# Three layer norms: the division by the deviation moved to the read-out of the next projection, the bias carried by a padding column, the means taken tile by tile

**Profile.** The page is one execution under the profiler, slowest core; times in us unless marked ns, Lnnn a source line. Parts: engine busy times, 40 slices in busy tenths (PEclk is TensorE's granted clock), DMA queues, the critical chain, the costliest instruction groups (busy, mean ns, idle before and its releaser), DMA issues.

```text
span 3166.4 us, 41955 instructions
## 1 busy us (share of the span) xinstructions
PE 2960.9 (94%) x16857; PEld 2750.0 (87%) x16857; DVE 1271.9 (40%) x2170; ACT 517.1 (16%) x891; POOL 661.2 (21%) x358
## 2 busy tenths in 40 slices
PE   7978778999998989999999999888899999999996
PEld 7978645777887979999999998788799999999994
DVE  3998024445755052222222223871332222222224
ACT  3011023222334040000000000420130000000002
POOL 3321000000000202332323321222123223332220
PEclk9987887566989999999999999989999999999998
DMA  4115540000001101111111110111111111111101
GB/s 147 55 33 155 118 146 27 1 1 1 1 1 41 59 19 41 47 46 46 41 45 46 40 46 27 40 41 34 34 34 47 40 40 40 53 44 42 46 13 57
DMA packets 82867, 145.21 MB, mean 46 GB/s; under 512 B 26382, under 2 KB 54286, under 8 KB 82446
## 3 DMA queue, kind: packets, MB, share of 16 engines
q1 hardware_dynamic: 60126, 129.68, 13.5%
q10 hardware_dynamic: 22640, 14.16, 1.5%
HBM read 134.88 MB, written 13.07 MB: 47 GB/s over the span
## 4 chain that ended last, share of the span: by engine, by line
PE 83%; DVE 10%; ACT 2%; issue 2%; DMA 1%; SPq 1%; DVEq 0%; ACTq 0%
PE PS L500 21%; PE PS L504 21%; PE PS L505 21%; PE PS L798 5%; PE PS L739 2%; DVE CA L1269 2%; PE PS L774 1%; PE PS L740 1%; PE PS L741 1%; DVE Y L1430 1%; PE PS L613 1%; PE PS L566 1%; DVE XL L1439 1%; PE PS L604 1%; PE PS L782 1%
## 5 line engine op out<-in xcount | busy, mean ns | idle before, releaser
L500 PE MATMUL PS<-XH,WH 128*128 128x364 f32 x3192 | 1057.9, 331 | 63.0 <-ACTq L963 16.8
L504 PE MATMUL PS<-XH,WL 128*128 128x364 f32 x3192 | 1057.4, 331 | 0.0
L505 PE MATMUL PS<-XL,WH 128*128 128x364 f32 x3192 | 1054.1, 330 | 0.0
L485 POOL CAST WH<-RAW 128x1024 fp32r<-128x1024 f32 x177 | 197.6, 1116 | 2387.7 <-PE PS L500 2076.1
L500 PEld LDWEIGHTS PS<-XH,WH 128*128 128x128 f32 x3192 | 606.3, 190 | 69.7 <-issue 40.0
L504 PEld LDWEIGHTS PS<-XH,WL 128*128 128x128 f32 x3192 | 606.5, 190 | 0.3
L505 PEld LDWEIGHTS PS<-XL,WH 128*128 128x128 f32 x3192 | 606.3, 190 | 0.0
L487 POOL TENSOR_TENSOR WL<-RAW,WH 128x1024 fp32r<-128x1024 f32 x177 | 464.7, 2625 | 14.2
L1605 DVE TENSOR_TENSOR HT<-SL,PS 128x1092 f32<-128x1092 f32 x44 | 56.9, 1293 | 862.2 <-PE PS L505 862.2
L500 PE MATMUL PS<-HH,WH 128*128 128x364 f32 x1056 | 352.1, 333 | 14.9 <-DVE HL L1611 8.1
L505 PE MATMUL PS<-HL,WH 128*128 128x364 f32 x1056 | 349.5, 331 | 0.0
(11 more groups left out here) (233 smaller groups left out, 2476.5 us busy)
## 6 DMA issues: line engine op xcount, KB each, us to landing
RAW<-wst SPq DMA_DIRECT2D x174, 512.0 KB, 3.5
KVP<-cache SPq DMA_DIRECT2D x64, 128.0 KB, 2.2
XRAW<-xT SPq DMA_DIRECT2D x8, 546.0 KB, 10.9
Y<-xT SPq DMA_DIRECT2D x8, 546.0 KB, 7.5
yT<-Y ACTq DMA_DIRECT2D x3, 1456.0 KB, 9.7
PG<-cache SPq DMA_DIRECT2D x64, 64.0 KB, 2.4
PG<-cache ACTq DMA_DIRECT2D x64, 64.0 KB, 2.4
win_old<-win_past SPq DMA_DIRECT2D x1, 4032.0 KB, 16.4
```

Of the source, the lines that this page charges most:

```text
L485: pool.tensor_copy(WH[:, s, :], RAW[:, s, :]).then_inc(hi_done, 1)
L500: mm = pe.matmul(out, w[0], x[0], start=start, stop=False)
L504: pe.matmul(out, w[1], x[0], start=False, stop=False)
L505: return pe.matmul(out, w[0], x[1], start=False, stop=stop)
```

**Starting point.**

| what | value |
| --- | --- |
| median of 3 runs (lowest, highest) | 3154.91 us (3152.82, 3200.85) |
| time of the profiled execution | 3168.19 us |
| its span in the profile | 3166.4 us |
| TensorE busy | 2960.9 us, 94% of the span |
| VectorE busy | 1271.9 us, 40% |
| ScalarE busy | 517.1 us, 16% |
| GpSimd busy | 661.2 us, 21% |
| mean granted clock of TensorE | 0.926 of full speed |
| chain of waits that ended last, by engine | TensorE 83%, VectorE 10%, ScalarE 2%, issue 2% |
| stretch 1300 to 1500 us (first FFN) | TensorE busy 199.48 of 200 us, 1,200 matmuls, clock 1.00 |
| stretch 1900 to 2100 us (second norm, pooling) | TensorE busy 185.40 of 200 us, clock 0.96 |
| stretch 2100 to 2300 us (pooling, third norm) | TensorE busy 169.70 of 200 us, clock 0.91 |

**Task.**

```python
def _swiglu(x, w1, w3, w2):
    return (jax.nn.silu(x @ w1) * (x @ w3)) @ w2
...
def _trunk(x, pos0, wb, cache_kv, page_table, state_win, state_conv, state_pool, p):
    for l in range(DEPTH):          # DEPTH = 2
        if l % 2 == 0:
            h, kv_n, win_n, conv_n = _nsa_conv_mixer(...)   # ends with concat(...) @ w_out
        else:
            h, pool_n = _pool_mixer(...)    # u = x @ w_in; windowed means of u; @ w_grp * scale; @ w_out
        x = _layer_norm(ALPHA * x + h, p['ln1_g'][l], p['ln1_b'][l])
        x = _layer_norm(ALPHA * x + _swiglu(x, p['w1'][l], p['w3'][l], p['w2'][l]), p['ln2_g'][l], p['ln2_b'][l])
```

**Modification.** Norms 1, 2 and 3 (the fourth stays whole) no longer divide before the next projection: XH and XL are made from the centred input times the gain, and VectorE multiplies the projection's PSUM result by RS (1/deviation per token) when it reads it. The first padding column of XH and XL holds the bias, so that column of each result is the bias's product, added at the next operation. The full norm in Y, needed for the residual, is made later. For norms 1 and 3 the means of chunks 0 and 1 are accumulated after each tile of the projection before (`early_mean`); variances of the three norms are taken between the chunks of `two_tiles` (`late_var`). In the last `second` of the first FFN the sums are interleaved with pieces of norm 2. Cut to its core:

```diff
-                    pe.wait_ge(wn_lo, KT * (NCH * (L - 1) + c + 1))
+                    pe.wait_ge(wn_lo, (KT * NCH + 1) * (L - 1) + KT * (c + 1) + (c == NCH - 1))
                     for q in range(2):
                         for k in range(KT):
                             mm = passes(PS[:, 3 * q + c, 0:CH], weight((n0 + q) % RING, k * P),
                                         (XH[:, k, c * CH:(c + 1) * CH], XL[:, k, c * CH:(c + 1) * CH]), k == 0, k == KT - 1)
                         if c == NCH - 1:
                             mm.then_inc(full[st], 1)
+                            if q == 0:
+                                late_var(L, c)
+                    if c < NCH - 1:
+                        late_var(L, c)
...
+            def early_mean(L, m):
+                pe.wait_ge(res_done, KT * (L // 2) + m + 1)
+                for c in range(2):
+                    mm = pe.matmul(PS[:, 6 + c, 0:CH], ones_d, Y[:, m, c * CH:(c + 1) * CH], start=(m == 0), stop=(m == KT - 1))
+                    if used[0] and m < KT - 1:
+                        mm.then_inc(w_free, used[0])
+                        used[0] = 0
+                    if m == KT - 1:
+                        mm.then_inc(ln_mean, 1)
+            def late_mean(L):
+                for k in range(KT):
+                    mm = pe.matmul(PS[:, 2, 0:CH], ones_d, Y[:, k, 2 * CH:3 * CH], start=(k == 0), stop=(k == KT - 1))
+                    if k == 0 and used[0]:
+                        mm.then_inc(w_free, used[0])
+                        used[0] = 0
+                mm.then_inc(ln_mean, 1)
+            def late_var(L, c):
+                pe.wait_ge(ln_sq, NCH * L + c + 1)
+                if c == 2:
+                    pe.wait_ge(ln_ve, NCH * L + 1)
+                sq = SQU if L == 2 else SQ
+                for k in range(KT):
+                    mm = pe.matmul(PS[:, 6 + c % 2, 0:CH], ones_d, sq[:, k, :], start=(k == 0), stop=(k == KT - 1))
+                mm.then_inc(ln_var, 1)
...
-            project("out", AT_OUT, KT)
+            project("out", AT_OUT, KT, mean_of=1)
...
                         if last and e == 2 * KT + 2:
                             wide_mean(2 * layer + 2, 1)
-                            wide_var(2 * layer + 2, 0)
+                            if layer == 1:
+                                wide_var(2 * layer + 2, 0)
...
+            def norm_high(L, g_at, before_last=None):
+                b, gain = NCH * L, PR_LN + g_at
+                bias = gain + KT
+                sq = SQU if L == 2 else SQ
+                for c in range(NCH):
+                    hi = min((c + 1) * CH, T)
+                    if c == NCH - 1:
+                        if before_last:
+                            before_last()
+                        act.activation(XH[:, :, T:T + 1], PR[:, bias:bias + KT, None], ACT.Copy).then_inc(wn_hi, 1)
+                    for k in range(KT):
+                        if k % 4 == 0:
+                            act.wait_ge(wn_cent, 2 * (NCH * (L - 1) + c) + k // 4 + 1)
+                        act.activation(XH[:, k, c * CH:hi], Y[:, k, c * CH:hi], ACT.Identity,
+                                       scale=PR[:, gain + k:gain + k + 1]).then_inc(wn_hi, 1)
+                    if c:
+                        act.wait_ge(ln_var, b + c)
+                    act.activation(sq[:, :, :], Y[:, :, c * CH:(c + 1) * CH], ACT.Square).then_inc(ln_sq, 1)
+                for c in range(NCH):
+                    act.wait_ge(ln_ve, b + c + 1)
+                    act.activation(RS[:, c, :], RS[:, c, :], ACT.Sqrt).then_inc(ln_sqrt, 1)
...
+            def norm_whole(L, g_at, c):
+                bias = PR_LN + g_at + KT
+                for k in range(KT):
+                    act.wait_ge(wn_scaled, KT * (NCH * (L - 1) + c) + k + 1)
+                    y = Y[:, k, c * CH:(c + 1) * CH]
+                    act.activation(y, y, ACT.Identity, bias=PR[:, bias + k:bias + k + 1]).then_inc(wn_y, 1)
...
+                    act.wait_ge(a1_done[q], it + (1 + ht_base[0]))
+                    if q or not first_pair:
+                        act.wait_ge(ht_done[1 - q], it * 1 + q + ht_base[0])
+                    act.activation(SL[:, :], A1[:, :], ACT.Silu, bias=A1[:, T:T + 1]).then_inc(silu_done[q], 1)
+                    act.wait_ge(ht_done[q], it + (1 + ht_base[0]))
+                    if not first_pair:
+                        act.wait_ge(y_full[1], it * 12 + 12 * ht_base[0])
+                    act.activation(HH[:, q, :], HT[:, q, :], ACT.Copy).then_inc(hh_done[q], 1)
...
+            def centre_half(L, c, h):
+                if h == 0:
+                    dve.wait_ge(ln_mean, NCH * L + c + 1)
+                bank = 6 + c if L % 2 and c < 2 else c
+                y = Y[:, 4 * h:4 * h + 4, c * CH:(c + 1) * CH]
+                dve.tensor_tensor(y, y, PS[:, bank:bank + 1, 0:CH].to_broadcast([P, 4, CH]), ALU.subtract).then_inc(wn_cent, 1)
...
+            def low(L, g_at, c, k):
+                gain = PR_LN + g_at
+                bias = gain + KT
+                n_hi = (KT * NCH + 1) * (L - 1) + KT * c + (c == NCH - 1)
+                at = slice(c * CH, min((c + 1) * CH, T))
+                if c == NCH - 1 and k == 0:
+                    dve.wait_ge(wn_hi, n_hi)
+                    dve.tensor_tensor(XL[:, :, T:T + 1], PR[:, bias:bias + KT, None], XHf[:, :, T:T + 1], ALU.subtract).then_inc(wn_lo, 1)
+                if k % 4 == 0:
+                    dve.wait_ge(wn_cent, 2 * (NCH * (L - 1) + c) + k // 4 + 1)
+                dve.wait_ge(wn_hi, n_hi + k + 1)
+                dve.scalar_tensor_tensor(out=XL[:, k, at], in0=Y[:, k, at], scalar=PR[:, gain + k:gain + k + 1],
+                                         in1=XHf[:, k, at], op0=ALU.mult, op1=ALU.subtract).then_inc(wn_lo, 1)
+            def plus_eps(L, c):
+                dve.wait_ge(ln_var, NCH * L + c + 1)
+                bank = 3 + c if L == 4 else 6 + c % 2
+                dve.tensor_scalar(RS[:, c, 0:min(CH, T - c * CH)], PS[:, bank, 0:min(CH, T - c * CH)], EPS, None, ALU.add).then_inc(ln_ve, 1)
+            def over(L, c):
+                dve.wait_ge(ln_sqrt, NCH * L + c + 1)
+                r = RS[:, c, 0:min(CH, T - c * CH)]
+                link(dve.reciprocal(r, r))
+            def scale(L, g_at, c):
+                gain = PR_LN + g_at
+                for k in range(KT):
+                    y = Y[:, k, c * CH:(c + 1) * CH]
+                    dve.scalar_tensor_tensor(out=y, in0=y, scalar=PR[:, gain + k:gain + k + 1], in1=RS[:, c, :],
+                                             op0=ALU.mult, op1=ALU.mult).then_inc(wn_scaled, 1)
+            pieces = [(c, k) for c in range(NCH) for k in range(-2, KT)]
...
+            def norm_low(L, g_at, done=0):
+                for c, k in pieces[done:]:
+                    piece(L, g_at, c, k)
+                dve.memset(RS[:, NCH - 1, T - (NCH - 1) * CH:CH], 1.0).then_inc(pad_ones, 1)
+                dve.wait_ge(pad_ones, L)
+                for c in range(NCH):
+                    plus_eps(L, c)
+                for c in range(NCH):
+                    over(L, c)
...
+            def ffn(st, ln, g_at):
                 def hidden(it, q):
+                    dve.wait_ge(full[st], it * 4 + (2 * q + 1))
+                    dve.tensor_tensor(chunks(A1[:, :]), banks(0), RS[:, :, :], ALU.mult).then_inc(a1_done[q], 1)
+                    dve.wait_ge(a1_done[q], it + (1 + pairs_done[0]))
+                    dve.sem_inc(set_free[st][0], 1)
                     dve.wait_ge(full[st], it * 4 + (2 * q + 2))
+                    dve.tensor_tensor(chunks(A3[:, :]), banks(1), RS[:, :, :], ALU.mult).then_inc(a3_done, 1)
+                    dve.wait_ge(a3_done, it * 2 + (q + 1 + 2 * pairs_done[0]))
+                    dve.sem_inc(set_free[st][1], 1)
                     dve.wait_ge(silu_done[q], it + (1 + pairs_done[0]))
-                    dve.tensor_tensor(chunks(HT[:, q, :]), chunks(SL[:, :]), banks(1), ALU.mult).then_inc(ht_done[q], 1)
+                    dve.scalar_tensor_tensor(out=HT[:, q, :], in0=A3[:, :], scalar=A3[:, T:T + 1], in1=SL[:, :],
+                                             op0=ALU.add, op1=ALU.mult).then_inc(ht_done[q], 1)
...
-                        if last and e in (KT + 2, 2 * KT + 2):
-                            wide_centre(L, c - 1)
+                        if last and L == 4 and c and m in (3, 4):
+                            centre_half(L, c - 1, m - 3)
+                        if last and L == 2 and e >= KT + 3:
+                            piece(L, 16, *pieces[e - KT - 3])
...
-                dve.wait_ge(up_in, 5 * e + 5)
+                dve.wait_ge(full["inc"], e + 1)
+                acc = banks(e % 2)
+                dve.tensor_tensor(UP[:, m, PH:PH + 2 * CH].rearrange("p (c t) -> p c t", c=2), acc[:, 0:2, :],
+                                  RS[:, 0:2, :], ALU.mult).then_inc(up_scaled, 1)
```

(197 more changed lines are left out.)

11 lines of the change are left out of this document (removed).

**Forecast.** TensorE was taken to bound the kernel in the FFNs, waiting at the norms for VectorE and ScalarE. With an FFN loss put at 44 us and nothing from the norms, 3155 + 40 = 3195 us, range 3160 to 3225.

**Outcome.** Run time went up by 3.9%.

| | before | changed |
| --- | --- | --- |
| median of 10 runs (lowest, highest) | 3198.51 us (3152.82, 3229.97) | 3287.32 us (3276.28, 3341.24) |
| ratio to before | 1 | 1.0386, 95% interval 1.0318 to 1.0454 |
| profiled execution, its span | 3168.19 us, 3166.4 us | 3405.85 us, 3403.8 us |

The change makes the kernel 3.9% slower.

A forecast was written before the change was run, and what follows sets the result against it.

The forecast's parts named there:

- the extra operation: Ahead of HT at the FFN's second stages: TensorE waits at least 1.4 us more, 22 times, 31 us.
- HT's hold-up: At the FFN's second stages: HT, reading only SBUF, is slowed while GpSimd splits the next weight; HL takes 1.95 us so.
- 2 us each is likelier: 44 us: TensorE's added wait at each of 22 second stages, extra operation and HT beside GpSimd's split together: 44 us.
- The way to slower that the prediction named: HT doubles to 2.6 us at every second stage (59 us), reciprocal stalls cost 10 us more: 3224 us; chance of slower 0.15.
- the norms give nothing: Norms 1 and 3 stay at about 66 us; norm 2's gain of perhaps 5 us is given back by the pooling loop.
- the matmuls for mean and variance stay: At norm 1: 32 matmul instructions took 10.05 us, so 5 us for each chunk remain.
- the early means lengthen the projection: In the projection ahead of norm 1, norm 3 likewise: means taken early add about 9 us.
- three reciprocals in a row: After the last variance of norm 1, norm 3 likewise: VectorE takes three of 2.35 us; TensorE stands about 6 us more.
- norms 1 and 3, held to be even: Norm 1 takes 66 us before and about 66 us again after the change; norm 3 likewise.
- norm 2 with the pooling loop, held to be even too: Norm 2 gains perhaps 5 us, which the pooling loop, with a longer read-out on VectorE, gives back.

**Why the prediction was wrong.**

**The outcome and its cause.** The changed kernel is 3.9% slower (ratio 1.0386, 1.0318 to 1.0454), outside the range of 3160 to 3225 us that was to hold it beside 3155 us before: by that ratio 3155 us become 3277. The main cause is that the product HT, which stands between the last matmul of a w3 tile and the first sums of the second FFN matrix, now reads two SBUF operands just when GpSimd splits the next weight. It takes 3.47 us where it took 1.29, behind a new read-out of 1.30 us, and TensorE, out of PSUM banks, stands 3.6 us and then starts its next 9 to 20 matmuls at its lower clock. With only GpSimd's split moved out of the way, the changed kernel came down from 110 us to 28 us over the kernel before; the read-out through SBUF alone, put into the kernel before, cost 106 us.

**Right: where the loss is.** The prediction looked for it at the second stages, 22 of them, in the extra operation and in HT's meeting with GpSimd. With the split moved away, the changed kernel still took 30.2 us more than with HT reading the w3 tile from PSUM again, 1.37 us for each of 22 stages; the prediction gave the extra operation 1.4 us and 31 us. These 30 us are read from two traces; the timed ratios of the two kernels (1.0063 and 1.0082) do not separate them.

**Wrong: the size of HT's hold-up.** The step that failed is "2 us each is likelier: 44 us". It meant 1.4 us for the extra operation and 0.6 for HT's hold-up, and took the 0.6 from HL, HT's remainder, which read two SBUF operands before and averaged 1.95 us in the first FFN. That mean hides two cases, which the trace of the kernel before shows one by one (start us, duration us):

```profile
1410.46 1.34 DVE L1611 TENSOR_TENSOR HL<-HT,HH 128x1092 fp32r<-128x1092 f32 x1 [0.62 <-ACT HH L1157]
1410.73 3.32 POOL L487 TENSOR_TENSOR WL<-RAW,WH 128x1024 fp32r<-128x1024 f32 x1
...
1434.61 2.40 POOL L487 TENSOR_TENSOR WL<-RAW,WH 128x1024 fp32r<-128x1024 f32 x1
1435.67 2.50 DVE L1611 TENSOR_TENSOR HL<-HT,HH 128x1092 fp32r<-128x1092 f32 x1 [1.18 <-ACT HH L1157]
```

All 21 HL in that mean met GpSimd's split. Ten started ahead of GpSimd's subtraction and took 1.34 us, and the subtraction took 3.32; the other eleven started about 1.05 us into it and took 2.50, ending some 1.15 us behind its end. Whichever started first kept its time, and the other made up the wait. HT meets the split at every second stage but the two last, where no weight is left to split and it took 1.36 us. It starts just behind GpSimd's subtraction of 2.35 us, so it waits for nearly all of it and ends 1.16 us behind it: it is 2.1 us longer, not 0.6. With one input in PSUM HT took 1.29 us beside GpSimd's cast, and sums with an input in PSUM their usual 0.53 us beside its subtraction; with two inputs in SBUF HT took 3.1 to 3.5 us beside the subtraction, and 1.36 us with the split out of the way. The Trainium skill's page "GPSIMD Engine Reference" states the sharing in its section "Specifications": the SBUF interfaces are shared with VectorE, with contention where its instruction has two SBUF inputs. The traces agree, with the numbers above; that section gives no size.

**Wrong: the clock was left out.** The prediction added up waits only. After a gap of 3.6 us 9 to 20 matmuls started 0.30 us apart and not 0.167 (granted clock 0.50), after one of 1.5 us they did not. A step of the second FFN took 77.4 us on average, 73.4 us with the split moved, and 72.0 us with w3 read from PSUM: of the 4.0 us that the split costs, 2.1 are gap and the other 1.9 the lower clock (a step's granted clock 0.96 to 0.98, not 1.00; the late starts of the slow matmuls add up to 2.0 us a step on average). Over 20 stages that makes 80 us; from the last residual add ahead of norm 1 to the end the traces with the split in place and with it moved differ by 81.6 us. The way to slower that the prediction named allowed 2.7 us a stage and 59 us; it was 5.4 us on 20 of the 22, extra operation, hold-up and clock together.

**Right in sum: the norms give nothing.** The prediction held that the matmuls for mean and variance stay, that the early means lengthen the projection by some 9 us, and that three reciprocals in a row hold TensorE up for 6 us. Measured: 7.3 us and 5.3 us. With HT reading w3 from PSUM and the rest of the change in place, everything behind the projection took 9.0 us less than before; less the 7.3 us the net is a gain of 1.7 us. At norm 3 the way from the last residual add past the first two FFN tiles fell from 65 to 54 us, and the projection ahead paid for part of it with its early means. That the sum is near nothing is partly luck: in the same trace norms 1 and 3, held to be even, each gained some 4 us after their early means, and norm 2 with the pooling loop, held to be even too, lost 5.

GpSimd's cast of one input takes part in the same way, if only few cases show it. At the first product of the first FFN in the changed kernel HT started 0.6 us into a cast and took 1.57 us, ending 1.14 us behind it; with the read-out alone the cast started 1.2 us before that product ended and took 2.11 us where it took 1.04 elsewhere.

What stays open: letting HT start ahead of the subtraction, so that GpSimd waits and not VectorE, was not tried. How the clock's fall goes with the length of the gap was not tried beyond the two gaps at the second stages. And why the timed ratio of the kernel with w3 read from PSUM, 1.0082, lies above its trace, by which it is 1.7 us faster than before, is not shown.

**What to carry to other kernels.**

Moving a scaling to the read-out of PSUM puts an intermediate into SBUF, and the next elementwise operation then has two SBUF inputs: see what GpSimd does at that moment, which of the two starts first, and whether one input can stay in PSUM. Where a release of a buffer starts GpSimd's work, the release can be held until VectorE's latency-critical operation is through; here that one move was worth 82 us by the traces. Price a VectorE operation between two TensorE stages by its start-to-end beside whatever runs then, not by a mean over all its calls, and count the lower clock after a gap as well as the gap.

**What the runs showed of the hardware.**

A VectorE product on two SBUF operands of 128x1092 fp32 and a GpSimd subtraction of 128x1024 fp32 did not run side by side: the one that started first kept its time and the other waited. Where the subtraction started first, it took 2.35 us and the product 3.47, against 1.36 us without GpSimd; in the kernel before, where VectorE's HL started 0.28 us ahead, HL took 1.34 us and the subtraction 3.32, against 2.4 us. VectorE operations with one input in PSUM kept their time beside GpSimd (1.29 us for HT beside the cast, 0.53 us for a sum beside the subtraction). HL had met the same split (1.34 or 2.50 us) at no cost to TensorE, which had no gap at a second stage but the last of each FFN; the change took the longer meeting off HL (1.32 us) and put it on HT. A TensorE gap of 3.6 us was followed by matmuls at the lower clock, a gap of 1.5 us was not.
